# Six sets of expert weights instead of five, the shared down weights loaded twice, and early rank sums gated apart on GpSimd for three tiles

### Which function is being tuned?

```python
scores = sigmoid(h2 @ w_router)                       # 64 experts, 6 chosen per row
eidx = top_k(select(scores + b_router), 6)            # best 4 of 8 groups first
wts = take(scores, eidx); wts = wts / wts.sum() * 2.5
a = silu(h2 @ w_gate[e]) * (h2 @ w_up[e]) * comb[..., e]
routed = sum over e of a @ w_down[e]                  # w_gate, w_up, w_down: 1 MB each per expert
shared = (silu(h2 @ w_sg) * (h2 @ w_su)) @ w_sd       # w_sd: 1 MB
x = x + g2 * (routed + shared)
y = rms(x) * g_final
```

### Which lines change?

A sixth set of weight buffers is made from memory that the router's tables held. The shared products of tiles 0 and 1 move from the middle of the expert loop to ahead of it; the shared down weights are loaded once for them, and once more, into another buffer, for tiles 2, 3 and 4. In the end rank 0 of tile 0 goes from VectorE to TensorE, whose order of products changes. For tiles 0, 1 and 2 GpSimd multiplies the ranks that VectorE has summed by the gate rows and adds them to `X`; for tile 3 VectorE does that itself; `routed` multiplies only what TensorE has summed.

```diff
 NI = NE + T * TOPK // SLOT
 IC = NI + 5
 YK = 8
-ON_PE = [(2, 1), (2, 1, 0), (2, 1, 0), (3, 2, 1, 0)]
+ON_PE = [(2, 1, 0), (2, 1, 0), (2, 1, 0), (3, 2, 1, 0)]
 NONE = 1 << 14
 OH_SPLIT = 3
...
         r_free = (G_OUT + 2) % 3
         r_late = [i for i in range(3) if i != r_free]
-        NS = 5
-        DN = [at(a_att + 4096 + 2048 * i, 2, D) for i in (3, 0, 1, 2)] + [at(a_tmp + 5120, 2, D)]
-        gu_base = [a_ring + 4096 * r_late[0], a_att, a_ring + 4096 * r_late[1], a_ring + 4096 * r_free, a_h]
+        NS = 6
+        DN = [at(a_att + 4096 + 2048 * i, 2, D) for i in (3, 0, 1, 2)] + [at(a_att + 4096 + 6 * 2048, 2, D), at(a_tmp + 5120, 2, D)]
+        gu_base = [a_ring + 4096 * r_late[0], a_att, a_ring + 4096 * r_late[1], a_ring + 4096 * r_free, a_h, a_att + 4096 + 4 * 2048]
         GUE = [at(b, 2, KC, FE) for b in gu_base]
         GE = [w[:, 0, :, :] for w in GUE]
         UE = [w[:, 1, :, :] for w in GUE]
...
         OHP.append(at(a_tmp + 3072 + TOPK * IC, TOPK, SLOT))
         assert 3072 + TOPK * (IC + SLOT) <= 4224
         WSD = at(oh_base, 2, D)
+        WSL = at(gu_base[NE % NS], 2, D)
         EJ = at(a_tmp + 4736, TOPK, NE)
-        DIAG = [at(o, n, P) for o, n in ((a_tmp + 4864, 2), (a_tmp + 2048, 3), (a_tmp + 2432, 3), (a_tmp + 2816, 3))]
+        DIAG = [at(o, n, P) for o, n in ((a_tmp + 4736, 3), (a_tmp + 2048, 3), (a_tmp + 2432, 3), (a_tmp + 2816, 3))]
         LATE = at(a_tmp + 4608, P)
         WTS = at(a_tmp + 3200, 3, P)[0:TS]
         WTQ = at(a_keep + 1152, 3, TS)
         YQ = at(a_att + 4096, 3, 2 * D)[:, :, 0:D]
         US = at(a_tmp, D)[0:TS]
-        FREED = {5: 4, 4: 0, 3: 1, 2: 2}
+        FREED = {5: 5, 4: 0, 3: 1, 2: 2}
         YW = {k: at(gu_base[j], 4, D) for k, j in FREED.items()}
         YW[0] = at(gu_base[3], 4, D)
...
         mask_ready, pos_done, start_ready, sidx_ready, rec_ready, ohi_ready, ohi_rest, ohp_ready, oh_done, idx_ready = map(
             sem, ("mask_ready", "pos_done", "start_ready", "sidx_ready", "rec_ready", "ohi_ready", "ohi_rest", "ohp_ready", "oh_done", "idx_ready"))
         g2_mm, g2_ready = sem("g2_mm"), sem("g2_ready")
+        sx_done = lam_bc
         exp_ld = [sem(f"exp_ld{i}") for i in range(NS)]
         gathered = [sem(f"gathered{i}") for i in range(2)]
         scattered = [sem(f"scattered{i}") for i in range(2)]
...
         wts_ready, wtq_done, wtq_ready = lam_sum, lam_exp, lam_neg
         LAM_BASE = 1
         sp_mark = nlam_ready
+        pre_ready, pre_added = x1_part, x1_ready
+        PRE_BASE = NT
+        POOL_PRE = 3
         block = ctx.enter_context(nc.Block())
...
         WOB = [(0, 1), (2, 3), (5, 6), (0, 1)]
         SGB = [(2, 3), (0, 1), (4, 5), (6, 7)]
         SDB = [(4, 5), (6, 7), (0, 1), (2, 3), (4, 4)]
-        HALF_TURNS = 4
         def sd_out(t, n):
...
             for j in range(4):
                 load_down(j, j)
             sp.wait_ge(start_ready, 1)
-            load_down(4, 4)
-            sp.wait_ge(exp_ld[4], 16)
+            load_down(5, 5)
+            sp.wait_ge(oh_done, NT * TOPK)
+            sp.dma_start(WSD, w_sd[0].rearrange("(f p) n -> p f n", p=P)).then_inc(sh_ld, 16)
+            sp.wait_ge(exp_ld[5], 16)
             sp.wait_ge(sg_done, 4)
             load_wide(3, 3)
             load_wide(4, 4)
-            sp.dma_start(WSD, w_sd[0].rearrange("(f p) n -> p f n", p=P)).then_inc(sh_ld, 16)
+            sp.wait_ge(sx_done, LAM_BASE + 1)
+            load_down(4, 4)
+            load_wide(5, 5)
             def refill(e, j, down):
...
             first = sp.value_load(START[0:1, NE - NS:NE - NS + 1], min_val=1, max_val=NI)
             sp.wait_ge(dn_done, first + 1)
             load_down(NE - 1, (NE - 1) % NS)
+
+            first = sp.value_load(START[0:1, NE - NS + 1:NE - NS + 2], min_val=1, max_val=NI)
+            sp.wait_ge(gu_done, first)
+            sp.dma_start(WSL, w_sd[0].rearrange("(f p) n -> p f n", p=P)).then_inc(sh_ld, 16)
             y_ranks = y_rows.rearrange("(t k) d -> t k d", k=YK)
             place = lambda k: k + (k >= 3)
...
             pool.wait_ge(gathered[1], (pairs + 2) * 16)
             pool.sem_inc(pool_mark)
+            pool.wait_ge(g2_ready, 1)
+            for t in range(POOL_PRE):
+                acc = y_row(t, 5)
+                pool.wait_ge(pre_ready, PRE_BASE + t + 1)
+                chain(pool.tensor_tensor(acc, acc, G2[0], ALU.mult))
+                pool.tensor_tensor(X[:, t, :], X[:, t, :], acc, ALU.add).then_inc(pre_added, 1)
             for t in range(NT):
                 pool.wait_ge(sq_done, 2 * NT + t + 1)
                 chain(pool.tensor_scalar(SS[:, t:t + 1], SS[:, t:t + 1], 1.0 / D, EPS, ALU.mult, ALU.add))
...
             pe.wait_ge(hg_staged, 1)
             turn_in()
             pe.wait_ge(wtq_ready, LAM_BASE + 1)
-            pe.wait_ge(exp_ld[4], 16)
+            pe.wait_ge(as_ready, 1)
+            pe.wait_ge(sh_ld, 48)
+
+            def shared_out(t, w=WSL):
+
+                r = ROWS[t]
+                for f, n in ((0, 0), (1, 0), (0, 1), (1, 1)) if t < 4 else ((0, 0), (0, 1), (1, 0), (1, 1)):
+                    last = pe.matmul(sd_out(t, n), SA[:, f, t * P:t * P + r], w[:, f, 512 * n:512 * n + 512], start=(f == 0), stop=False)
+                return last
+
+            shared_out(0, WSD)
+            shared_out(1, WSD).then_inc(sx_done, 1)
+            pe.wait_ge(exp_ld[5], 16)
             def experts(e, count, turns):
                 lo = pe.value_load(START[0:1, bass.ds(e, 1)], min_val=0, max_val=NI - 1)
...
                             item(i, j, j)
                     lo, hi = hi, after
-            def shared_out(t):
-
-                r = ROWS[t]
-                for f, n in ((0, 0), (1, 0), (0, 1), (1, 1)) if t < 4 else ((0, 0), (0, 1), (1, 0), (1, 1)):
-                    pe.matmul(sd_out(t, n), SA[:, f, t * P:t * P + r], WSD[:, f, 512 * n:512 * n + 512], start=(f == 0), stop=False)
-
-            with pe.Fori(0, HALF_TURNS) as g:
-                experts(g * NS, NS, g)
-            pe.wait_ge(as_ready, 1)
-            pe.wait_ge(sh_ld, 48)
-            shared_out(0)
-            shared_out(1)
-            with pe.Fori(HALF_TURNS, NE // NS) as g:
+            with pe.Fori(0, NE // NS) as g:
                 experts(g * NS, NS, g)
             experts(NE // NS * NS, NE % NS, NE // NS)
             items = pe.value_load(START[0:1, NE:NE + 1], min_val=1, max_val=NI)
...
                 if k == ON_PE[t][-1]:
                     last.then_inc(sd_done, 1)
-            for t in (2, 3):
-                pe.wait_ge(g2_ready, t - 1)
-                shared_out(t)
+            pe.wait_ge(sh_ld, 64)
+            rank_out(0, 2)
+            pe.wait_ge(g2_ready, 1)
+            shared_out(2)
+            rank_out(0, 1)
+            rank_out(1, 2)
+            pe.wait_ge(g2_ready, 2)
+            shared_out(3)
+            rank_out(1, 1)
             rank_out(3, 3)
-            for t in range(4):
-                rank_out(t, 2)
-            for t in range(4):
-                for k in ON_PE[t][-2:] if t else (1,):
-                    rank_out(t, k)
+            rank_out(2, 2)
+            rank_out(3, 2)
+            rank_out(2, 1)
+            rank_out(0, 0)
+            rank_out(1, 0)
+            rank_out(2, 0)
+            rank_out(3, 1)
+            rank_out(3, 0)
             pe.wait_ge(acc_ready, 1)
             shared_out(4)
             pe.wait_ge(yb_ld[4], 16)
...
             act.wait_ge(rank_ld[5], RANK_IN[5])
             first_term(0)
             gate_rows(1)
+            diagonals(1)
             first_term(1)
-            for t in range(1, 4):
-                diagonals(t)
+            diagonals(2)
+            diagonals(3)
             first_term(2)
             first_term(3)
             for t in range(NT):
...
             def routed(t):
                 acc = y_row(t, 5)
-                if t == 0:
-                    dve.wait_ge(yb_ld[0], 16)
-                    add_rank(0, 0)
                 dve.wait_ge(sd_done, t + 1)
+                dve.wait_ge(g2_ready, 2)
+                if t < POOL_PRE:
+                    dve.wait_ge(pre_added, PRE_BASE + t + 1)
                 for n in range(2):
-                    a = acc[:, 512 * n:512 * n + 512]
-                    ins = dve.tensor_tensor(a, a, sd_out(t, n), ALU.add)
+                    c = slice(512 * n, 512 * n + 512)
+                    ins = dve.tensor_tensor(acc[:, c], sd_out(t, n), G2[0][:, c], ALU.mult)
                 ins.then_inc(acc_ready, 1)
                 dve.wait_ge(acc_ready, t + 1)
-                dve.wait_ge(g2_ready, 2)
-                chain(dve.tensor_tensor(acc, acc, G2[0], ALU.mult))
                 dve.tensor_tensor(X[:, t, :], X[:, t, :], acc, ALU.add).then_inc(fin_x, 1)
             def routed_sample():
...
                 for k in (4, 3) if t < 3 else (4,):
                     dve.wait_ge(rank_ld[k], RANK_IN[k])
                     add_rank(t, k)
+                if t < POOL_PRE:
```

(6 more changed lines are left out.)

### What did one profiled run look like?

The page is one execution under the profiler, slowest core; times in us unless marked ns, Lnnn a source line. Parts: engine busy times, 40 slices in busy tenths (PEclk is TensorE's granted clock), DMA queues, the critical chain, the costliest instruction groups (busy, mean ns, idle before and its releaser), DMA issues.

```text
span 1098.2 us, 19189 instructions
## 1 busy us (share of the span) xinstructions
PE 1043.5 (95%) x6411; PEld 610.4 (56%) x6412; DVE 399.5 (36%) x972; ACT 278.9 (25%) x733; POOL 295.4 (27%) x499
## 2 busy tenths in 40 slices
PE   4999999999998999999999989999999999999894
PEld 1677755555666445865555545555555555555541
DVE  3633310664765126842222221222222222222157
ACT  3200003665754004121112111211111111111132
POOL 1000002003441000333443433443434433434312
PEclk9999999999999999999999999999999999999997
DMA  8822245005770006769999999999999999999882
GB/s 339 295 77 77 77 172 184 4 1 189 288 257 1 0 1 232 276 237 391 360 327 404 415 416 413 414 415 415 411 399 376 398 413 413 415 412 413 340 325 92
DMA packets 80515, 304.29 MB, mean 277 GB/s; under 512 B 13478, under 2 KB 15592, under 8 KB 63064
## 3 DMA queue, kind: packets, MB, share of 16 engines
q1 hardware_dynamic: 63480, 268.26, 62.4%
q0 software_dynamic: 16336, 33.08, 8.0%
q10 hardware_dynamic: 656, 2.36, 0.5%
HBM read 290.52 MB, written 33.82 MB: 295 GB/s over the span
## 4 chain that ended last, share of the span: by engine, by line
PE 55%; DMA 8%; DVE 2%; ACT 1%; issue 1%; SPq 1%; POOL 0%; ACTq 0%; POOLq 0%; DVEq 0%
PE bank L1149 25%; PE bank L1156 12%; DMA arena<-in_w_down 8%; PE bank L1060 5%; PE bank L1142 4%; PE bank L746 1%; PE bank L747 1%; PE bank L1206 1%; PE bank L1237 1%; PE bank L1161 1%; PE bank L1066 1%; PE bank L1122 1%; SPq L404 0%; DVE arena L2021 0%; DVE arena L2041 0%
## 5 line engine op out<-in xcount | busy, mean ns | idle before, releaser
L1149 PE MATMUL bank<-arena 128*64 128x256 f32 x2880 | 335.1, 386 | 10.3 <-DMA arena<-in_w_down 10.3
L1149 PEld LDWEIGHTS bank<-arena 128*64 128x64 f32 x2880 | 203.9, 138 | 116.3 <-issue 26.8
L2010 DVE COPY arena<-bank 128x512 f32<-128x512 f32 x90 | 62.3, 692 | 347.1 <-PE bank L1149 347.1
L1156 PE MATMUL bank<-arena 128*64 128x512 f32 x728 | 171.9, 592 | 0.6 <-DVE arena L2003 0.6
L610 POOL DMA_INDIRECT arena<-h_rows,arena x94 | 99.3, 1056 | 80.9 <-POOL arena L607 79.0
L618 POOL DMA_INDIRECT y_rows<-arena x91 | 93.1, 1024 | 84.0 <-POOL arena L615 40.3
L795 PE MATMUL bank<-arena 128*128 128x288 f32 x448 | 108.9, 406 | 0.3 <-DVE arena L1653 0.3
L795 PEld LDWEIGHTS bank<-arena 128*128 128x128 f32 x448 | 85.0, 190 | 24.5 <-issue 1.1
L1515 ACT ACTIVATE arena<-bank 128x128 f32<-128x128 f32 x90 | 25.0, 278 | 269.5 <-PE bank L1149 269.5
L2003 DVE COPY arena<-bank 128x512 f32<-128x512 f32 x91 | 62.9, 691 | 78.2 <-PE bank L1156 78.2
L1156 PEld LDWEIGHTS bank<-arena 128*64 128x64 f32 x728 | 53.0, 137 | 65.0 <-issue 51.5
(11 more groups left out here) (297 smaller groups left out, 1075.5 us busy)
## 6 DMA issues: line engine op xcount, KB each, us to landing
arena<-in_w_gate SPq DMA_DIRECT2D x64, 1024.0 KB, 13.9
arena<-in_w_up SPq DMA_DIRECT2D x64, 1024.0 KB, 16.6
arena<-in_w_down SPq DMA_DIRECT2D x64, 1024.0 KB, 17.9
arena<-in_w_ada SPq DMA_DIRECT2D x8, 2048.0 KB, 11.0
arena<-in_w_in SPq DMA_DIRECT2D x5, 2048.0 KB, 7.9
arena<-in_w_ada SPq DMA_DIRECT2D x8, 1024.0 KB, 17.1
arena<-y_rows SPq DMA_DIRECT2D x4, 2048.0 KB, 17.7
arena<-in_w_out SPq DMA_DIRECT2D x2, 2048.0 KB, 9.6
```

Source lines behind the costliest of these rows:

```text
L1149: last = pe.matmul(bank[0][n * SLOT:n * SLOT + SLOT, 0:2 * P].rearrange("p (g f) -> p g f", f=P), HGT[:, k % 4, k // 4, :], w[:, :, n * P: ...
L1156: last = pe.matmul(bank[3][n * SLOT:n * SLOT + SLOT, :], AE[:, f, :], DN[j][:, f, 512 * n:512 * n + 512], start=(f == 0), stop=(f == 1))
L2010: dve.tensor_copy(hgt, bank[1][:, :]).then_inc(hgt_ready, 1)
```

### How long did it take before?

| what | us |
|---|---|
| time, median of 3 runs (range) | 1097.81 (1095.07 to 1101.51) |
| the profiled execution: its own time, its span | 1099.99, 1098.2 |
| TensorE busy in the span | 1043.5 (95%) |
| expert loop, first gate-and-up to last down product | 482 to 1048 |
| TensorE's waits for expert weights in it (L1149) | 10.3, in 6 waits |
| VectorE, one tile in `routed`: L2037 twice, L2041, L2042 | 1.28 together, 1.22, 1.22 |
| VectorE, `finish` (L2021) | 1.28 |
| loads of rank 1, issue to landing, median of 4 | 5.1 |

### What did the forecast say?

The prediction took the expert loop as bounded by TensorE and DMA in turn; 6 us gained in the loop less 5 lost in the tail gave 1096 us, no change to speak of, range 1087 to 1105.

### What happened to the run time?

Run time went up by 0.93%.

The changed kernel takes 1107.62 us (1105.2 to 1110.63, 4 runs); the kernel before takes 1096.44 us in the same comparison (1094.63 to 1101.51, 4 runs). The ratio is 1.0093, 95% interval 1.007 to 1.0116: slower by 0.9%. The profiled execution took 1107.35 us, with a span of 1105.6.

A forecast was written before the change was run, and what follows sets the result against it.

The forecast's parts named there:

- The loop, six us earlier: Expert loop: a sixth buffer set fills holes in DMA and saves a slow-clock episode, ending the loop some 6 us earlier.
- The wait for a rank, five us: Tail, TensorE: rank 1, wanted near 1055.6 us, is issued 1053.4 to 1055.2 and takes 5 to land: some 5 us waiting.
- the ways to be slower: Loop and tail: only 2 us from the loop, rank 2 late, slow clock, tail loses 9 us: 1105 us; slower 0.23.
- Tile 0 summed after more products: Tail, TensorE: tile 0 is complete after two shared and nine rank products, 22.7 us, instead of two and six, 17.5.
- VectorE's last passes five us shorter: Tail, VectorE: a pass of 1.22 us less in each of four tiles; shorter tiles get back 5 us.

### Why was the prediction wrong?

The forecast was 1096 us, no change to speak of: the loop would end 6 us earlier and the tail give 5 back. The changed kernel takes 1107.62 us, a ratio of 1.0093 (1.007 to 1.0116). The main cause lies behind the last item, in TensorE's new order of products: it now asks first for rank 2 of tile 0, and stands still 10.94 us until that load lands. The tail grew from 50.2 to 62.9 us, so it lost 12.7 us in the two profiles where 5 were forecast; and the 6 us that the loop was to win did not come, so the sum was off by about as much there. A second, lower limit lay hidden behind TensorE's order: the gating on GpSimd, which slows VectorE.

**The loop, six us earlier: mechanism seen, size missed.** It was said that a sixth set fills the holes in DMA where all buffers are taken, the early holes hardly, because the shared products ahead of the loop delay every refill. The early hole did stay (320 GB/s where 303 stood), and the late ones filled, from 377 and 381 to 394 and 409. But the profiled loop went only from 567.1 to 563.3 us, and in six further profiles with six sets it took 562.1 to 567.2. With only the six sets, the second load of the shared weights and the two shared products ahead of the loop, and the old tail behind, the kernel took 1098.24 us, a ratio of 1.0008 (0.9991 to 1.0025): of the 6 us nothing can be measured. TensorE's waits for weights moved, from 635 and 644 to 693, 720 and 729 us, and still summed to 6.8 to 10.8 us in the seven profiles, against 10.3. Here the deeper buffer moved the waits and did not remove them: from 600 to 700 us DMA ran at 414 GB/s both before and after.

**The wait for a rank, five us: this step failed.** The sum priced rank 1, wanted near 1055.6 us, and took rank 2, wanted ahead of it, as landed; that rank 2 could be late stood merely among the ways to be slower, at 9 us for the whole tail. The trace of the kernel before could have told: rank 2 was issued there at 1045.62 us and took 10.3 us, so it landed near 1055.9, and the new order wants it from about 1050.3. In the changed kernel it took 15.2 us from issue to landing. TensorE waited 10.94 us for it, and the first rank product behind the wait ran at half the clock, 3.58 us instead of 1.73. Rank 1 had landed by then and made no wait of its own. With the two shared products put ahead of the rank products, which changes nothing else, the kernel took 1102.4 us, ratio 1.0043; waits of 1.12 us for rank 2 and 3.29 us for rank 1 were left. With the old order and GpSimd's gating kept there was none; with the old order and nothing gated on GpSimd there was one of 1.59 us for rank 2, in which VectorE was still busy.

**Tile 0 summed after more products: right.** Two shared and nine rank products were counted as 22.7 us. From the end of the wait to tile 0 (1055.69 to 1079.9) it took 24.2 us, 1.9 of it by the clock. **VectorE's last passes five us shorter: right.** From their first to their end they took 25.0 us before (1067.85 to 1092.9) and 20.3 after (1079.96 to 1100.3). So they began 17.4 us later, counted from the loop's end, and 4.7 came back: 12.7.

**Not priced: the gating on GpSimd.** The sum had no term for it, and gave no reason. The trace reads as if GpSimd's multiplication and addition and VectorE's additions took turns: 2.34 us of GpSimd, 1.28 of VectorE, 3.21 of GpSimd less the 1.28 that would be a wait for VectorE, and 1.28 of VectorE again make 6.83 us, and one round lasts 6.85 (1051.96 to 1058.81). The Trainium skill, "SBUF — State Buffer", section "Who interferes with whom", says that a VectorE instruction with two SBUF inputs contends with a GpSimd instruction that reads SBUF, and that such contention is an exclusive lock; the trace agrees, at 3.34 us for an addition that takes 1.28 alone. VectorE's seven additions took 19.2 us, and 9.0 with nothing gated on GpSimd.

In the changed kernel that cost nothing that can be measured: with the gating moved to VectorE alone the time was 1107.06 us, ratio 1.0087, since VectorE waited for TensorE anyway. With TensorE's old order put back and GpSimd's gating kept it showed: 1102.13 us, ratio 1.0031, VectorE without a wait for TensorE ahead of its last passes. With both put back the kernel took 1095.19 us, ratio 0.9992 (0.9974 to 1.001). By the ratios, the order cost 0.95% where GpSimd gates nothing (1.0087 to 0.9992) and 0.62% where it does (1.0093 to 1.0031), some 10 and 7 us; the gating cost 0.39%, some 4 us, with the old order (6.9 us by the two medians, 2.8 by the tails of the two profiles, 54.1 and 51.3), and nothing that shows with the new one. The costs do not add: the later of two engines sets the end.

Left open: why rank 2 landed 15.2 us after its issue and not 10.3. The second load of the shared weights (1 MB) is a candidate. It had landed near 1033.0 us, before rank 2 was issued, but ranks 5, 4 and 3 between them took 23.7, 22.7 and 19.7 us where they took 19.6, 18.9 and 16.5 before, so a delay may have been handed on. The length of the loop goes with it too: of the seven profiles with the second load, the four whose loop took 565.9 to 567.2 us have 12.9 to 13.0 us for rank 2, and the three with 562.1 to 563.3 us have 15.1 to 15.2. A kernel without the second load was not tried.

### What carries over to other kernels?

When products are put in a new order on an in-order engine, write the landing time of every operand beside the time at which it is wanted, and begin with those that are on the chip already; here 7.1 us of ready work stood behind a load that was 11 us away. Before work is given to an idle GpSimd, look whether VectorE runs instructions with two SBUF inputs at the time: here such an addition went from 1.28 to 3.34 us. And when one undone part changes nothing, undo it together with the other before it is called free: the larger cost hides the smaller.

### What did the hardware show that was not expected?

In TensorE's wait of 10.94 us the granted clock fell from full (1.00 from 1042 to 1046 us) to half, from 2.4 to 1.2 GHz, and it stayed there into the first products behind it. The windows of the changed kernel (the last columns are the granted clock, DMA's share and GB/s):

```profile
1046.00:1050.00 4.00, 0.00 (x0) 0.00 (x0) 1.28 (x1) 4.00 (x12) 0.00 (x0) 0.84 0.67 211
1050.00:1054.00 4.00, 0.00 (x0) 0.00 (x0) 3.31 (x2) 3.03 (x6) 2.04 (x1) 0.50 1.01 405
1054.00:1058.00 4.00, 2.31 (x3) 1.17 (x4) 3.96 (x2) 0.00 (x0) 3.51 (x2) 0.50 1.01 404
```

And the earlier issue of the ranks brought nothing in the changed kernel. All four were issued 2.9 to 5.3 us earlier than in the kernel before, and ranks 5, 4, 3 and 2 landed near 1038.6, 1044.6, 1050.4 and 1055.6 us, against 1038.9, 1044.3, 1050.1 and 1055.9. That is no rule: over the seven profiles with the second load rank 2 landed later when it was issued later, near 1053.6 us for an issue at 1038.39 and near 1059.6 for one at 1046.72.
